# Layer 1's branch gates as one 512-column operand, a GLU product moved, scores reordered

**Profile.** One profiled execution on the slowest core, in us unless ns is written; L12 is line 12 of the kernel. 1 busy time (PEld: TensorE's weight loads), 2 busy tenths in 40 slices (PEclk: granted clock), 3 DMA queues, 4 the chain that ended last, 5 costly groups with the idle time before them and its releaser, 6 DMA issues.

```text
span 1212.5 us, 17645 instructions
## 1 busy us (share of the span) xinstructions
PE 1194.4 (99%) x6762; PEld 985.3 (81%) x6762; DVE 862.6 (71%) x1286; ACT 525.0 (43%) x882; POOL 199.0 (16%) x163
## 2 busy tenths in 40 slices
PE   8999999999999999999999999999999999999997
PEld 6777766688888898888888888889779999888886
DVE  5675776586887487678755565789887877766666
ACT  4442554522534352312232222456564555655554
POOL 1006993000001200000000000302991002000000
PEclk9999999999999999999999999999999999999999
DMA  9956322035464436557664664336534675766662
GB/s 328 290 174 186 84 55 86 19 86 139 112 179 128 156 106 192 155 159 216 183 199 148 207 204 154 94 93 151 137 110 118 170 209 144 207 196 190 186 194 87
DMA packets 263203, 188.86 MB, mean 156 GB/s; under 512 B 15011, under 2 KB 248785, under 8 KB 263121
## 3 DMA queue, kind: packets, MB, share of 16 engines
q1 hardware_dynamic: 262784, 187.60, 52.7%
q10 hardware_dynamic: 337, 0.15, 0.0%
HBM read 186.67 MB, written 1.05 MB: 155 GB/s over the span
## 4 chain that ended last, share of the span: by engine, by line
PE 93%; DVE 2%; ACT 1%; issue 0%; DMA 0%; DVEq 0%; ACTq 0%
PE bank L2196 19%; PE bank L2197 18%; PE bank L2198 18%; PE bank L2237 6%; PE bank L2235 3%; PE bank L2697 2%; PE bank L2699 2%; PE attended L2738 2%; PE bank L2698 2%; PE probsT L2727 1%; PE bank L2840 1%; PE bank L2841 1%; PE bank L2842 1%; PE scores L2718 1%; PE bank L2317 1%; PE scores L2560 1%
## 5 line engine op out<-in xcount | busy, mean ns | idle before, releaser
L424 DVE TENSOR_TENSOR Wlo<-Wraw,Whi 128x1024 fp32r<-128x1024 f32 (+3 forms) x295 | 326.3, 1114 | 94.3 <-ACT Whi L413 93.1
L413 ACT ACTIVATE Whi<-Wraw 128x1024 fp32r<-128x1024 f32 (+5 forms) x299 | 270.9, 921 | 126.1 <-PE bank L2198 73.7
L2196 PE MATMUL bank<-Hhi,Whi 128*128 128x512 f32 (+1 forms) x786 | 285.5, 363 | 1.0 <-issue 0.9
L2197 PE MATMUL bank<-Hlo,Whi 128*128 128x512 f32 (+1 forms) x786 | 281.6, 358 | 0.0
L2198 PE MATMUL bank<-Hhi,Wlo 128*128 128x512 f32 (+1 forms) x786 | 281.5, 358 | 0.0
L2196 PEld LDWEIGHTS bank<-Hhi,Whi 128*128 128x128 f32 x786 | 148.4, 189 | 29.9 <-issue 8.1
L2197 PEld LDWEIGHTS bank<-Hlo,Whi 128*128 128x128 f32 x786 | 148.5, 189 | 22.1 <-issue 1.0
L2198 PEld LDWEIGHTS bank<-Hhi,Wlo 128*128 128x128 f32 x786 | 148.5, 189 | 22.1
L2196 PE MATMUL bank<-Uhi,Whi 128*128 128x512 f32 (+1 forms) x350 | 128.8, 368 | 0.0
L2197 PE MATMUL bank<-Ulo,Whi 128*128 128x512 f32 (+1 forms) x350 | 126.5, 361 | 0.0
L2198 PE MATMUL bank<-Uhi,Wlo 128*128 128x512 f32 (+1 forms) x350 | 126.5, 361 | 0.0
(11 more groups left out here) (327 smaller groups left out, 1992.1 us busy)
## 6 DMA issues: line engine op xcount, KB each, us to landing
Wraw<-in_w_ff SPq DMA_DIRECT2D x126, 512.0 KB, 3.9
Wraw<-in_w_in SPq DMA_DIRECT2D x76, 512.0 KB, 4.1
ATT<-in_w_mod SPq DMA_DIRECT2D x58, 512.0 KB, 4.5
Wraw<-in_w_o SPq DMA_DIRECT2D x16, 512.0 KB, 4.3
ACC<-in_w_mod SPq DMA_DIRECT2D x14, 512.0 KB, 4.4
Wraw<-in_w_mla_o SPq DMA_DIRECT2D x8, 512.0 KB, 3.5
ATT<-in_w_mod SPq DMA_DIRECT2D x12, 256.0 KB, 7.2
Wraw<-in_w_kv_b SPq DMA_DIRECT2D x12, 256.0 KB, 4.0
```

Of the source, the lines that this page charges most:

```text
L413: last = act.activation(hi, raw, ACT.Copy)
L424: last = eng.tensor_tensor(lo, raw, hi.bitcast(F32), ALU.subtract)
L2196: pe.matmul(dst, sh, mh, start=j == 0, stop=False)
L2197: pe.matmul(dst, sh, ml, start=False, stop=False)
```

**Timings so far.**

| | before |
|---|---|
| median of 3 runs | 1214.21 us |
| profiled execution: time | 1214.31 us |
| profiled execution: span | 1212.5 us |
| TensorE busy | 1194.4 us (99%) |
| VectorE busy | 862.6 us (71%) |
| ScalarE busy | 525.0 us (43%) |
| granted TensorE clock | 0.998 |

**Task.**

```python
proj = h @ w_in[l]
y_conv = conformer_conv(proj[..., KV_A_END:GLU_END], ...)    # a * sigmoid(g) -> width-31 conv -> norm -> w
y_sc = short_conv(proj[..., GLU_END:SC_END], ...)
g_att, g_conv, g_sc = split(sigmoid(proj[..., SC_END:GATE_END]), 3)
x = x + g1 * ((g_att * att + g_conv * y_conv + g_sc * y_sc) @ w_o[l])
```

**Patch.** Three parts. First, Hhi and Hlo become two halves of one tensor Hb. In layer 1 a gate tile of the branch stage multiplies Whi with both in one matmul of 512 columns; Whi·Hhi and Wlo·Hhi gather in one half of the bank, Whi·Hlo in the other. ScalarE copies the second half to TG, VectorE adds the first half to it one step later, and ScalarE takes the tanh of the sum in SBUF. Second, in layer 1's projections the second GLU product is issued inside the norm of the queries, ahead of their low parts. Third, in layer 0's attention nope_scores(3) is issued ahead of turn(1, 1), with a wait of its own for the exponentials, and one weight split on VectorE goes behind soften(1).

```diff
-        Hhi = sb("Hhi", [P, DT, T], F32R)
-        Hlo = sb("Hlo", [P, DT, T], F32R)
+        Hb = sb("Hb", [P, 2, DT, T], F32R)
+        Hhi, Hlo = Hb[:, 0], Hb[:, 1]
...
 # ScalarE, group()
+                    def tanh_of_halves(j):
+                        act.wait_ge(drained[gates[j].bank], gates[j].drained)
+                        if before:
+                            act.wait_ge(drained[before[j].bank], before[j].drained)
+                        act.activation(TG[:, j, half[0]], TG[:, j, half[1]], ACT.Tanh, scale=0.5).then_inc(branch_tanh, 1)
                     for j in range(2):
                         look(next(nxt))
-                        if before:
-                            act.wait_ge(drained[before[j].bank], before[j].drained)
-                        copy_out(TG[:, j, 0:TQ], TQ, ACT.Tanh, 0.5)
+                        if l:
+                            gates.append(at.tile())
+                            if j:
+                                tanh_of_halves(0)
+                            act.wait_ge(tile_done, gates[j].done)
+                            act.activation(TG[:, j, half[1]], banks[gates[j].bank][:, half[1]],
+                                           ACT.Copy).then_inc(branch_side, 1)
+                        else:
+                            (as before)
...
                         look(next(nxt))
+                        if l and j == 0:
+                            tanh_of_halves(1)
                         outs.append(at.tile())
...
 # VectorE, projections
+                def chunk_and_glu():
+                    nonlocal glu_out
+                    step_in()
+                    glu_out = glu(1)
+                glu_out = glu(0)
+                normed(l, TQ, 3, 2, QT, QG, between=chunk_and_glu if l else None)
+                if l == 0:
+                    glu_out = glu(1)
+                through(glu_out)
...
 # VectorE, pair()
-                    look(next(looks))
+                    if l:
+                        look(next(looks))
                     at.tile()
                     soften(1)
-                    if l:
+                    if l == 0:
+                        look(next(looks))
+                    else:
                         do_taps(min(1, TAPS_IN_PAIR[l]))
...
 # VectorE, group()
+                    def sum_of_halves(j):
+                        t = gates[j]
+                        dve.wait_ge(branch_side, sides.next())
+                        dve.tensor_tensor(TG[:, j, half[1]], banks[t.bank][:, half[0]], TG[:, j, half[1]],
+                                          add).then_inc(drained[t.bank], 1)
                         gates.append(at.tile())
+                        if l and j:
+                            sum_of_halves(0)
...
                         look_and_fold(next(nxt))
+                        if l and j == 0:
+                            sum_of_halves(1)
                         t = full()
-                        dve.wait_ge(drained[gates[j].bank], gates[j].drained)
+                        if l:
+                            dve.wait_ge(branch_tanh, tanhs.next())
+                        else:
+                            dve.wait_ge(drained[gates[j].bank], gates[j].drained)
...
 # TensorE
+            def tile_of_pairs():
+                slot, t = chunk(), new_tile()
+                both = banks[t.bank][:, :].rearrange("p (s n) -> p s n", s=2)
+                for j in range(DT):
+                    w = slice(j * P, (j + 1) * P)
+                    if j == 0:
+                        pe.matmul(both, Whi[:, slot, w], Hb[:, :, j, half[0]], start=True, stop=False)
+                    last = pe.matmul(banks[t.bank][:, half[0]], Wlo[:, slot, w], Hhi[:, j, half[0]], start=False, stop=False)
+                    if j:
+                        last = pe.matmul(both, Whi[:, slot, w], Hb[:, :, j, half[0]], start=False, stop=j == DT - 1)
+                last.then_inc(tile_done, 1)
...
                         nope_scores(2)
+                        pe.wait_ge(exp_done, at.unit.n + 4)
+                        nope_scores(3)
                         turn(1, 1)
-                        nope_scores(3)
...
                     for j in range(2):
-                        tile_of(P, DT, H, 0, TQ)
+                        if l:
+                            tile_of_pairs()
+                        else:
+                            tile_of(P, DT, H, 0, TQ)
```

More of the change, by code:

```diff
@@ L319, in build @@
         tap_head = sem("tap_head")
+        branch_tanh = sem("branch_tanh")
+        branch_side = sem("branch_side")
         turned_keys = sem("turned_keys")
@@ L1119, in group @@
                 def group(mean=None, squares=None, inside=None):
-                    before = outs[-2:]
+                    before, gates = outs[-2:], []
+                    def tanh_of_halves(j):
[3 more added lines that the diff above has]
+                        act.activation(TG[:, j, half[0]], TG[:, j, half[1]], ACT.Tanh, scale=0.5).then_inc(branch_tanh, 1)
                     for j in range(2):
                         look(next(nxt))
-                        if before:
-                            act.wait_ge(drained[before[j].bank], before[j].drained)
-                        copy_out(TG[:, j, 0:TQ], TQ, ACT.Tanh, 0.5)
+                        if l:
[6 more added lines that the diff above has]
+                        else:
+                            if before:
+                                act.wait_ge(drained[before[j].bank], before[j].drained)
+                            copy_out(TG[:, j, 0:TQ], TQ, ACT.Tanh, 0.5)
                         if j == MEAN_AFTER[l] and mean:
@@ L1674, in _, with glu @@
                     dve.wait_ge(padded, 2)
-                for j in range(2):
-                    if j:
-                        normed(l, TQ, 3, 2, QT, QG, between=step_in if l else None)
+                def glu(j):
                     t = full()
@@ L1682, in _ @@
                                                  drained[t.bank], 1)
-                through(t)
+                    return t
+                def chunk_and_glu():
[7 more added lines that the diff above has]
+                through(glu_out)
                 def tap(start, blocks):
@@ L1870, in look_and_fold @@
                     looked += 1
+                tanhs, sides = Tally(), Tally()
                 def group(i, taps=0, mean=None, squares=None, inside=None):
                     gates, before = [], outs[-2:]
+                    def sum_of_halves(j):
[3 more added lines that the diff above has]
+                                          add).then_inc(drained[t.bank], 1)
                     if squares and l:
```

**Estimate beforehand.** TensorE was taken to bound the kernel, so only a shorter matmul stream and closed gaps count. The terms -0.8 - 0.9 - 0.9 + 0.4 = -2.2 us gave 1212.0 us, range 1210.2 to 1213.8.

**Outcome.** The edit cost 0.76% of the run time.

The kernel after takes 1223.53 us (median of 4 runs, 1222.9 to 1223.89) against 1214.2 us before: a ratio of 1.0076, 95% interval 1.0064 to 1.0088. It is 9.3 us slower.

What follows compares the result with a forecast made beforehand.

Steps and rivals of the forecast that it cites:

- the added work: 16 more VectorE adds and ScalarE passes: 0.4 us given back behind the last gate, as both engines have slack on average.
- The way to the other side that was named: Added work delays VectorE's weight splits through eight groups; TensorE waits about half a microsecond per group: 1216 us; no separate chance.
- The stream: Layer 1's branch gate tiles: matmuls in the new form save 0.006 us for each of 128 blocks, 0.8 us less.
- The moved GLU product: Layer 1's projections: issuing the second GLU product ahead of the queries' low parts closes TensorE's 0.94 us gap, gaining 0.9 us.
- The reordered scores: Layer 0's attention: scores between two transposes and a split behind the scaling close most of 0.8 and 0.4 us waits: 0.9 us.
- The two small parts: The moved GLU product in layer 1's projections and reordered scores in layer 0's attention, forecast to gain 0.9 us each.

**Why the prediction was wrong.**

The main cause of the slowdown: in layer 1's branch stage each add of halves was put behind a weight split in VectorE's queue, and ScalarE's tanh, which needs that add, was put ahead of the copy and the high part of the next weights in ScalarE's queue. VectorE's next split needs that high part. The two engines so take turns: in 68 us ScalarE waited 25.7 us for adds, where with the old gates it waited 20.4 us for TensorE's own tiles. (VectorE's wait for high parts is no sign of the loss: 15.5 us after, 15.1 us with the old gates.) TensorE, whose banks the adds free and whose weights the splits prepare, stood behind them. The stage grew from 65.2 to 75.7 us. With nothing but the adds moved ahead of the splits the kernel took 1213.94 us instead of 1223.53 us. With the old gates put back it took 1212.51 us, so all of the loss, 11.0 us against that kernel, belongs to the gates.

That both queues are strictly first in, first out is stated by the Trainium skill, in PSUM — Partial Sum Buffer, Engine vs sequencer instructions. The trace agrees: ScalarE stood 1.63 us ahead of one tanh while the copy behind it, whose tile's last product had started at 989.44 us, ran only at 991.49 us.

Point by point:

- The prediction priced the added work at 0.4 us, lost behind the last gate alone, because both engines "have slack on average". This step failed. The stretch behind the last gate lost 2.5 us, of which 1.59 us were a wait for a late low part of weights. The eight groups ahead of it, which the sum put at nothing, lost 7.9 us. VectorE was busy 71% of the span before and after, and for 56.4 of the stage's 75.7 us; its slack did not help, because the time went into a chain that runs through two queues. Of the 11.0 us, 8.1 us came back when the tanh was taken from the bank without waiting for the add (1215.46 us), and 9.6 us when the adds moved, which also frees the banks earlier.
- Where the chain cost the time: in late groups without other traffic it cost some 0.3 us a group. They started 7.55 and 7.54 us apart (976.19, 983.74, 991.28 us), where TensorE's own work for a group takes 7.0 us (931.12 to 938.13 us, the first group) and the kernel before took 7.3 and 7.2 us. Two groups lost far more, 4.5 and 2.4 us against before, measured between the starts of their gate tiles. There the convolution's norm also goes to and fro between the engines: in the first of them its sums waited 1.43 us for VectorE, and a branch product 0.90 us and the next group's first gate tile 1.45 us for adds. That the norm made the loss larger there is read from these waits; no run took it apart.
- The way to the other side that was named (the added work delays weight splits, half a microsecond per group, 1216 us) is real, but the amount of work is not what cost most. With the same 16 adds and 16 passes added to the old gates, where nothing waited for them, the kernel took 1215.14 us, 2.6 us more than without. The order cost most of the rest, and the forecast gave no price for it.
- The stream was to save 0.8 us: the mechanism was right, the size too small. Two gate tiles went from 5.76 to 5.59 us, which is 1.4 us over eight groups. The feed-forward's rate of 0.354 us per block was taken for the new form; the gates ran at 0.349 us. One matmul fewer per block at the same columns so saved 11 ns, not 6. The trace of before had this already: four feed-forward tiles in a row took 11.18 us for 32 blocks, 0.349 us each, and the five blocks that were read lay in a slower one of them. A difference of a few nanoseconds from one pair of rows was too coarse for 128 repeats. The Trainium skill, TensorE: Matmul & The Clock Gate, Back-to-back issue gap, gives about 2.5 ns of fixed issue for a matmul alone, by which the estimate would be 0.3 us; the measurement, with a weight load for each matmul, decides.
- The moved GLU product was to give 0.9 us. The gap that it aimed at did close, but a gap of 1.19 us opened some ten microseconds later, in front of a product whose weights VectorE splits behind the short convolution; the stretch ended 0.3 us behind. Closing the gap moved TensorE forward, but not VectorE: its split came 1.9 us earlier than before (848.77 against 850.70 us), less than the 2.3 us by which all had been ahead already. This reason is read from the traces; no run took it apart.
- The reordered scores were to give 0.9 us and gave 2.0 us. The waits that the profile named were read too high: the 0.8 us for scaled probabilities were a sum over the whole span, and one of the two waits, 0.4 us, lay in layer 1, where it still stands. In layer 0 the named waits were 0.8 us in all, and they went, as argued. The gain is larger because there were gaps that no wait row lists, such as 0.85 us between the starts of a score product and the transposes behind it, where two successive pieces now start 0.53 us apart. In the second pair it took 2.62 us from the third transposes (174.43 us) to the last score products (177.05 us) before, and takes 2.18 us now (173.40 to 175.58 us).

The two small parts were to give 1.8 us together, and with the old gates put back the kernel was 1.8 us faster than before. That match is luck: one part gave 1.1 us more than forecast, the other lost 0.3 us instead of gaining 0.9 us. The forecast of 1212.0 us is near that kernel and not near the change.

**What to carry to other kernels.**

Before adding a hand-over between two engines that already hand work to each other, follow one round through both queues in order and add up its durations: if the round is longer than the bottleneck's own work for the same unit, as 7.5 us against 7.0 us here, the average slack of the engines is of no use. Ask of a waiting engine not how long it waits but for whom: with the old gates ScalarE waited 20.4 us for TensorE and the stage lost nothing; with the new ones it waited 25.7 us for VectorE and the stage lost 10.4 us. An add that another engine waits for, or that frees a bank, belongs ahead of the long independent operation in its queue, not behind it; here that order alone was worth 9.6 us. And a closed gap was no gain where the engine behind the next wait did not move forward too.

**What the runs showed that was not expected.**

A matmul of 512 columns in place of two of 256 saved 11 ns per block of channels (0.360 to 0.349 us), though the columns streamed are the same; the busy sum of TensorE does not show it, since the modelled ends overlap. And work that nothing waited for, 16 passes of ScalarE and 16 adds of VectorE in a stage where VectorE was busy for 52.3 of 69.0 us before (933 to 1002 us), still cost 2.6 us; 1.2 us of it stand in the trace as TensorE's waits for late low parts of weights.
